# The down projections of the second feed-forward, with the array cut into two tiles of 64 rows

## What was changed

The 15 calls of `ff_down` in `ff2_step` become calls of a new function, `row_tiled_down`. Each matmul of 128 rows of contraction becomes two of 64 rows: `e` = 0 in the upper half of the array, `e` = 1 in the lower. The two stand next to each other in the order and belong to different token tiles, so to different banks. For a slab there are four phases of three such pairs: `turn_` 0 with column halves 0 and 1, then `turn_` 1 with both again, in which the two halves of the array have exchanged their token tiles. After both turns each bank has got its full 128 rows. Two array halves must not write one bank at the same time, so each phase waits until the one that last used its two banks is over: a new semaphore `bank_left` is raised at the end of phases 0, 1 and 2, `mm_done` at the end of phase 3 as before. Three pairs of another phase always lie between. Down of chunk 15, the up projections and the first block's feed-forward stay as they were.

```diff
+            def row_tiled_down(n, at, first, j0, i=None):
+                half = P // 2
+                for k in range(2):
+                    q = (n + k) % RING
+                    pe.wait_ge(s.lo_done, n + k + 1 if i is None else i * 12 + n + k + 1)
+                    for turn_ in range(2):
+                        for b in range(2):
+                            phase, left = 2 * turn_ + b, 6 * j0 + 3 * k
+                            if phase == 1 and (i is not None or j0 + k > 0):
+                                done = n + k if k else n - 2
+                                pe.wait_ge(s.mm_done, done if i is None else i * 12 + done)
+                            elif phase != 1 and (i is not None or left + phase > 0):
+                                left += phase - 1 if phase else 0
+                                pe.wait_ge(s.bank_left, left if i is None else i * 18 + left)
+                            for l, r in ((h_hi, w_hi), (h_hi, w_lo), (h_lo, w_hi)):
+                                for e in range(2):
+                                    a, rows = e ^ turn_, slice(e * half, (e + 1) * half)
+                                    ins = nc.tensor.matmul(bank[:, 4 + 2 * a + b, :], l[rows, at + k, a * P:(a + 1) * P],
+                                                           r[rows, q, b * 512:b * 512 + 512],
+                                                           start=first and k == turn_ == 0 and l is h_hi and r is w_hi, stop=False)
+                            ins.then_inc(s.mm_done if phase == 3 else s.bank_left, 1)
...
-                    ff_down(n3 + 4 + 4 * e, 2 * e, first and e == 0, False,
-                            lambda: pe.wait_ge(s.up_lo, e + 1 if i is None else i * 3 + e + 1), i, h)
+                    pe.wait_ge(s.up_lo, e + 1 if i is None else i * 3 + e + 1)
+                    row_tiled_down(n3 + 4 + 4 * e, 2 * e, first and e == 0, e, i)
```

More of the change, by code:

```diff
@@ L221 @@
     "bias_in gate_half mix_scaled mix_taken mix_ready mix_turned mix_hi mix_lo "
-    "up_low up_summed up_square up_hi up_lo last_down"
+    "up_low up_summed up_square up_hi up_lo bank_left last_down"
 ).split()
```

## The computation

```python
D_FF_2 = 4 * D_MODEL          # 4096
h2 = rms_norm_2(x, norm2_g[l])
x = x + jnp.square(jax.nn.relu(h2 @ w_ff_up[l])) @ w_ff_down[l]
```

## Baseline

| | |
|---|---|
| time, median of 2 runs | 791.9 us (791.77 to 792.04) |
| the profiled execution, first to last instruction | 790.3 us |
| PE busy | 785.6 us (99%), 4684 matmuls |
| PEld busy | 667.0 us (84%) |
| DVE busy | 594.2 us (75%) |
| ACT busy | 469.6 us (59%) |
| granted TensorE clock | 1.000 of full speed over the span |

### One profiled run, no edit

The page is one execution under the profiler, slowest core; times in us unless marked ns, Lnnn a source line. Parts: engine busy times, 40 slices in busy tenths (PEclk is TensorE's granted clock), DMA queues, the critical chain, the costliest instruction groups (busy, mean ns, idle before and its releaser), DMA issues.

```text
span 790.3 us, 12177 instructions
## 1 busy us (share of the span) xinstructions
PE 785.6 (99%) x4684; PEld 667.0 (84%) x4684; DVE 594.2 (75%) x977; ACT 469.6 (59%) x673; POOL 4.5 (1%) x16
## 2 busy tenths in 40 slices
PE   9999999999999999999999999999999999999998
PEld 7888889888888888888888888888888888888886
DVE  6996789987878788679898973677775765556654
ACT  6876556655656666987566655656644654434542
POOL 0000000000000000000000000010000000000000
PEclk9999999999999999999999999999999999999999
DMA  9873354664655663736645376323656555665551
GB/s 325 285 256 107 108 160 160 214 208 164 203 187 194 200 229 113 248 125 212 211 140 182 107 243 230 107 82 134 216 174 194 171 189 177 211 201 177 181 185 53
DMA packets 84653, 143.49 MB, mean 182 GB/s; under 512 B 3904, under 2 KB 44672, under 8 KB 84352
## 3 DMA queue, kind: packets, MB, share of 16 engines
q1 hardware_dynamic: 83888, 141.82, 54.4%
q10 hardware_dynamic: 720, 1.05, 0.4%
HBM read 141.29 MB, written 1.05 MB: 180 GB/s over the span
## 4 chain that ended last, share of the span: by engine, by line
PE 98%; DMA 1%; ACTq 0%; ACT 0%; DVE 0%; issue 0%
PE bank L539 21%; PE bank L540 21%; PE bank L541 21%; PE bank L628 15%; PE bank L633 8%; PE bank L401 3%; PE bank L1039 2%; PE bank L1041 1%; PE bank L612 1%; PE bank L1106 1%; PE bank L1179 1%; DMA arena<-in_x_turned 1%; PE bank L1208 1%; PE bank L615 0%; PE bank L786 0%; PE bank L1136 0%
## 5 line engine op out<-in xcount | busy, mean ns | idle before, releaser
L1901 DVE TENSOR_TENSOR w_lo<-raw,w_hi 128x1024 fp32r<-128x1024 f32 (+1 forms) x254 | 302.5, 1215 | 55.0 <-ACT w_hi L1350 54.2
L1350 ACT CAST w_hi<-raw 128x1024 fp32r<-128x1024 f32 (+1 forms) x254 | 259.8, 1047 | 122.9 <-PE bank L541 112.9
L539 PE MATMUL bank<-w_hi,h_both 128*128 128x512 f32 x352 | 140.4, 399 | 0.0
L540 PE MATMUL bank<-w_lo,h_both 128*128 128x512 f32 x352 | 137.5, 391 | 0.0
L541 PE MATMUL bank<-w_hi,h_both 128*128 128x512 f32 x352 | 137.4, 390 | 0.0
L539 PE MATMUL bank<-w_hi,a_both 128*128 128x512 f32 (+1 forms) x318 | 124.6, 392 | 0.0
L540 PE MATMUL bank<-w_lo,a_both 128*128 128x512 f32 (+1 forms) x318 | 123.6, 389 | 0.0
L541 PE MATMUL bank<-w_hi,a_both 128*128 128x512 f32 (+1 forms) x318 | 123.6, 389 | 0.0
L628 PE MATMUL bank<-a_both,w_hi 128*128 128x512 f32 x512 | 121.5, 390 | 0.0
L628 PEld LDWEIGHTS bank<-a_both,w_hi 128*128 128x128 f32 x512 | 95.5, 188 | 19.3
L539 PEld LDWEIGHTS bank<-w_hi,h_both 128*128 128x128 f32 x352 | 66.2, 188 | 14.4 <-issue 1.5
(11 more groups left out here) (242 smaller groups left out, 891.6 us busy)
## 6 DMA issues: line engine op xcount, KB each, us to landing
raw<-in_w_in SPq DMA_DIRECT2D x45, 1024.0 KB, 5.2
raw<-in_w_up SPq DMA_DIRECT2D x22, 1024.0 KB, 5.1
raw<-in_w_ff_up SPq DMA_DIRECT2D x16, 1024.0 KB, 5.4
raw<-in_w_ff_down SPq DMA_DIRECT2D x16, 1024.0 KB, 5.0
raw<-in_w_down SPq DMA_DIRECT2D x11, 1024.0 KB, 4.9
raw<-in_w_out SPq DMA_DIRECT2D x8, 1024.0 KB, 5.1
raw<-in_w_gla_branch SPq DMA_DIRECT2D x4, 1024.0 KB, 5.1
raw<-in_w_attn_branch SPq DMA_DIRECT2D x2, 1024.0 KB, 5.1
```

The costliest lines, as they stand in the source:

```text
L539: nc.tensor.matmul(dst, l_hi, r_hi, start=start, stop=False)
L540: nc.tensor.matmul(dst, l_hi, r_lo, start=False, stop=False)
L1350: nc.scalar.copy(dst, raw_half(m % RAW, half, size, cols)).then_inc(s.hi_done, 1)
L1901: nc.vector.tensor_tensor(dst, raw_half(n // 2 % RAW, n % 2, size, cols), h, ALU.subtract).then_inc(s.lo_done, 1)
```

## Measured

Run time went up by 0.81%.

The changed kernel takes 798.39 us (median of 2 runs, 798.25 to 798.53) beside 791.9 us before: a ratio of 1.0081, with a 95% interval of 1.0065 to 1.0097. It is 6.5 us slower, where +6.0 us was forecast. The profiled execution has a span of 796.7 us beside 790.3.

A forecast was written before the change was run, and what follows sets the result against it. TensorE's own stream was taken to bound the kernel. Pairs, bank waits, moved waits and more instructions cost 0, changes of tiling 15 x (0.19 + 0.21) = +6.0 us: 791.9 + 6.0 = 797.9 us, range 796 to 800 (50%).

The forecast's parts named there:

- TensorE's own stream sets the time: Whole changed stretch: TensorE is busy 99% of the span and waits for nobody; one chunk takes 11.01 us.
- A pair takes 227 ns, cost 0: Down projections: two 64-row fp32r matmuls run at once at one whole-array matmul's price, bounds 216 to 454 ns; change 0.
- 0.19 inwards, 0.21 outwards, +6.0 us: Borders of each down projection: changing from whole array to halves costs 0.19 us, back 0.21 us, 15 times.
- Waits for a bank, slack 0.26 us, cost 0: Phases of the down projection: the signal comes 0.26 us before the waiting weight load would start, so cost 0.
- The waits moved to a register instruction: `lo_done` is waited for ahead of the down projection's matmuls, with three microseconds of room: cost 0.
- more instructions: Down projection: a chunk issues 96 instructions, 57 ns each, where line 870 issues at 15 ns each: cost 0.
- the 11 ns vanish in pairs: Rival, down projections: the 11 ns of each matmul that are not streaming disappear, a pair takes 216 ns: 793.9 us; 20%.
- each member pays them: Rival, down projections: both matmuls of a pair pay the 11 ns, a pair takes 238 ns: 801.9 us; 12%.
- the pair takes turns: Rival, down projections: the two matmuls do not run at once at fp32r's rate, 454 ns a pair: 880 us; 7%.
- the waits for a bank bite: Rival, phase borders: a waiting weight load isn't taken ahead, each of 120 phases shows 0.11 us: 811 us; 6%.
- the changes cost little: Rival, borders of the down projections: the 0.19 and 0.21 us are mostly waiting for signals: 792 to 793.6 us; 5%.

The follow-up runs named there:

- the one 64-row matmul: Kernel before the change, with one added 64-row, 256-column matmul ahead of each down projection: 799.5 us; its control on all 128 rows: 794.86 us.
- four changes a chunk: Changed kernel with only the first slab in pairs, its second turn moved behind part of the whole-array second slab: 805.16 us, ratio 1.0173.
- 24 and 24 apart: Changed kernel without exchange and bank waits, each chunk's 24 upper-half matmuls ahead of its 24 lower-half ones: 868.41 us, ratio 1.0967.
- the exchange in the up projections: Changed kernel with the up projections of chunks 2 to 15 also in 64-row pairs, the halves exchanging two banks: 797.33 us, ratio 1.0069.

## Afterwards

### Why the prediction was right, point by point

**TensorE's own stream sets the time.** It held: the chain is 99% TensorE, and the span's 6.4 us are nearly 15 times the period's growth (6.6).

**A pair takes 227 ns, cost 0.** It held: 0.227 us over 18 pairs, and 5.47 us for 24 of them where no change of tiling is near. The plain float32 rows of the attention were a good guide to fp32r, but no row ahead of the run excluded 216 or 238 ns. A second member cost 1.3 ns, within the 2 ns read from the earlier trace rows.

**0.19 inwards, 0.21 outwards, +6.0 us.** The mechanism held: the one 64-row matmul gives 0.40 a round trip, and four changes a chunk double the loss. The term was sized a little low: 0.19 and 0.24 by the chain, 15 x 0.43 = 6.5 us. The step that failed is the 0.21 outwards. It was taken from the distance between the last pair and the second matmul behind it, and so left out what comes later: 16 starts of line 628 took 3.78 us, where 3.63 and the 0.11 of the late load make 3.74. The timeline of the changed kernel, read in narrower windows, shows where, with starts at 719.42, 721.05 and 722.87: after the late load come seven distances of 233 ns, then eight of 227. Why stays open. The places in the profile were named too narrowly as well: the single distance at each end was to carry 0.19 and 0.21 us, and carried 0.10 and 0.09. The rest came with the distances behind it.

**Waits for a bank, slack 0.26 us, cost 0.** The cost of 0 held: without the waits the kernel takes 798.45 us. The slack itself was not measured.

**The waits moved to a register instruction, and more instructions, cost 0.** They held as far as runs show: no wait of TensorE in the changed kernel, and with 24 instructions fewer a chunk (and their 24 loads) only 0.5 us were saved.

**The rivals.** That the 11 ns vanish in pairs (793.9) and that each member pays them (801.9) both fell with the 227 ns. The reason set down for the second, that starts are given out one after the other, is not borne out: a second member costs 1.3 ns, and the halves start side by side even from three matmuls apart in the program. That the pair takes turns (880) fell. With 24 and 24 apart most pairs are lost and the time comes to 868, by the order in the program and not, as this rival had it, by the rate of the results. That the waits for a bank bite (811) fell for this placing; the exchange in the up projections shows that it is a real price, 0.35 us a time, if nothing lies between. That the changes cost little (792 to 793.6) fell with the single 64-row matmul.

### What to carry to other kernels

Here two 64-row tiles took as long for their columns as the whole array (0.227 us), so splitting a 128-row contraction had nothing to give, the weight loads being hidden already; read the distance between starts and where the load begins before splitting. Count the changes between whole array and tiles and charge 0.40 to 0.445 us for each round trip, as measured here at the full clock: keep tiled work together, or keep it away from a stream of whole-array matmuls. Where two halves must not meet in a bank, put work between a bank's last matmul by one half and its first by the other: with a phase of three pairs (0.68 us) the exchange was free, with nothing it cost 0.35 us, and nothing between the two was tried.

### What was not expected of the hardware

TensorE pairs matmuls of the two row halves by itself: 3 and 3 apart ran as if interleaved (798.55 beside 798.39 us), and at a border between longer runs 3.3 to 3.4 matmuls found a partner. So the order inside a small group of the two halves is free for other purposes, but long runs of one half are not.

One half of the array costs almost as much as both. The upper half alone took 797.92 us, the two halves 798.39.

A change of tiling costs more than the gap that is seen at it: behind the last pair, line 628 starts 0.09 us late, and 0.15 us more follow within its 16 matmuls.
